# The multiplication by the roots on VectorE, the scaling of rows on GpSimd, and a new order of the work

## The edit

`weigh`, which multiplies the gated input by the roots, moves from GpSimd to VectorE, with the setting of the roots of the first token. `norm_x` and `norm_x1`, which scale the rows in the two normalisations, move from VectorE to GpSimd; the semaphores that they raise change their names with them, and one wait is added. The order of the calls on all five engines is laid out anew. On GpSimd, each scaling now stands behind its inverse root.

```diff
-            def norm_x(kt, i):                       # VectorE
-                sub = SUB0[kt] + i
-                v.wait_ge(s["g_rs"], sub + 1)
-                src = xs[i] if kt == 0 else xt[sub % 2]
-                v.tensor_scalar(out=xn[:, i, :], in0=src[:], scalar1=stat[:, 8 + i:9 + i], scalar2=None, op0=ALU.mult).then_inc(s["d_xn"], 1)
...
-            def norm_x1(m, i):                       # VectorE
...
+            def weigh(n):                            # VectorE
+                i = 2 * (n % 2)
+                v.wait_ge(s["a_sr"], n // 2 + 1)
...
+                v.wait_ge(s["d_ti"], n + 1)
+                v.tensor_tensor(out=thi[n % 3][:], in0=thi[n % 3][:], in1=a2[:, i:i + 2, :], op=ALU.mult).then_inc(s["d_mu"], 1)
+
             def scan(n, j):
                 if j == 0:
-                    v.wait_ge(s["g_mu"], n + 1)
+                    v.wait_ge(s["d_mu"], n + 1)
...
-            def weigh(n):                            # GpSimd
-                i = 2 * (n % 2)
-                g.wait_ge(s["a_sr"], n // 2 + 1)
-                g.wait_ge(s["d_ti"], n + 1)
...
-                g.tensor_tensor(out=thi[n % 3][:], in0=thi[n % 3][:], in1=a2[:, i:i + 2, :], op=ALU.mult).then_inc(s["g_mu"], 1)
+            def norm_x(kt, i):                       # GpSimd
+                sub = SUB0[kt] + i
+                g.wait_ge(s["g_rs"], sub + 1)
+                src = xs[i] if kt == 0 else xt[sub % 2]
+                g.tensor_scalar(out=xn[:, i, :], in0=src[:], scalar1=stat[:, 8 + i:9 + i], scalar2=None, op0=ALU.mult).then_inc(s["g_xn"], 1)
+
+            def norm_x1(m, i):                       # GpSimd
+                g.wait_ge(s["g_rs"], 33 + 4 * m + i + 1)
+                if m > 0 and i == 0:
+                    g.wait_ge(s["p_t2"], 8 * m)
+                g.tensor_scalar(out=xn2[:, i, :], in0=x1b[m % 2][i][:], scalar1=stat[:, 20 + i:21 + i], scalar2=None, op0=ALU.mult).then_inc(s["g_xn2"], 1)
...
                 if q >= 2:
-                    e.wait_ge(s["d_xn"], 4 + q - 1)   # SyncE, load_xt: the buffer of the rows before
+                    e.wait_ge(s["g_xn"], 4 + q - 1)
...
             load_ident()                             # GpSimd's list
-            for k in range(0, 4):
-                rstd_x(0, k, 1)
+            rstd_x(0, 0, 1)
+            norm_x(0, 0)
+            rstd_x(0, 1, 1)
+            norm_x(0, 1)
+            rstd_x(0, 2, 1)
+            norm_x(0, 2)
+            rstd_x(0, 3, 1)
+            norm_x(0, 3)
             load_x(0)
             load_x(1)
...
             rstd_x(1, 0, 2)
+            norm_x(1, 0)
+            norm_x(1, 1)
             load_gb(0)
             load_gb(1)
...
             rstd_x(2, 0, 1)
-            weigh(0)
-            weigh(1)
+            norm_x(2, 0)
             keep_state(0)
             keep_state(1)
```

More of the change, by code:

```diff
@@ L503, in tensor @@
             u_half(0, 3, 0)
+            gates(7, 0)
             u_half(0, 3, 1)
[L505 to L510, removed]
+            for k in range(0, 3):
+                transpose(4, k)
+            gates(7, 1)
+            for k in range(3, 8):
                 transpose(4, k)
@@ L529, in tensor @@
             gate_b(0, 5)
+            branch_b(0, 4)
+            gate_b(0, 6)
             for k in range(0, 3):
@@ L560, in tensor @@
                 pool_win(1, k)
+            gates(9, 1)
+            pool_win(1, 3)
+            pool_win(1, 4)
             project_x(11, 0)
-            for k in range(3, 7):
+            for k in range(5, 8):
                 pool_win(1, k)
+            gate_b(1, 1)
             project_x(11, 1)
@@ L665, in tensor @@
             branch_b(2, 7)
-            for k in range(0, 3):
+            gate_b(3, 1)
+            pool_win(3, 0)
+            project_x(19, 0)
+            for k in range(1, 5):
+                pool_win(3, k)
+            project_x(19, 1)
+            for k in range(5, 8):
                 pool_win(3, k)
             gates(18, 0)
[L669 to L675, removed]
+            project_y(16, 0)
+            project_y(16, 1)
             branch_b(3, 0)
@@ L843, in tensor @@
             gate_a(3, 5)
-            for k in range(0, 8):
-                transpose2(0, k)
-            mix_out(1, 3, 0)
-            mix_out(1, 3, 1)
             branch_a(3, 4)
             gate_a(3, 6)
+            mix_out(0, 2, 1)
+            mix_out(0, 3, 0)
+            mix_out(0, 3, 1)
+            mix_out(1, 0, 0)
+            mix_out(1, 0, 1)
+            mix_out(1, 1, 0)
             branch_a(3, 5)
@@ L857, in tensor @@
             mix_out(2, 1, 0)
+            branch_a(3, 6)
+            for k in range(0, 8):
+                transpose2(1, k)
             mix_out(2, 1, 1)
-            branch_a(3, 7)
             mix_out(2, 2, 0)
             mix_out(2, 2, 1)
+            branch_a(3, 7)
             mix_out(2, 3, 0)
@@ L867, in tensor @@
             mix_out(3, 1, 1)
-            for k in range(0, 8):
-                transpose2(2, k)
             mix_out(3, 2, 0)
             mix_out(3, 2, 1)
+            transpose2(2, 0)
+            transpose2(2, 1)
             mix_out(3, 3, 0)
+            transpose2(2, 2)
+            transpose2(2, 3)
             mix_out(3, 3, 1)
-            for k in range(0, 4):
+            for k in range(4, 8):
+                transpose2(2, k)
+            for k in range(0, 12):
                 up(0, k)
-            for k in range(0, 8):
+            for k in range(0, 3):
                 transpose2(3, k)
-            for k in range(4, 32):
+            up(0, 12)
+            for k in range(3, 6):
+                transpose2(3, k)
+            up(0, 13)
+            transpose2(3, 6)
+            up(0, 14)
+            transpose2(3, 7)
+            for k in range(15, 32):
                 up(0, k)
@@ L1129, in scalar @@
             squares(2)
+            squares(3)
+            roots(3)
             evict_mg(6)
-            squares(3)
+            tanh_gate(4, 0)
             evict_mg(8)
-            roots(3)
+            square_x(3, 2)
+            evict_x(6, 0)
             evict_mg(10)
-            square_x(3, 2)
-            tanh_gate(4, 0)
+            evict_x(6, 1)
+            square_x(3, 3)
             evict_mg(12)
-            square_x(3, 3)
             tanh_gate(4, 1)
@@ L1141, in scalar @@
             decay(4)
-            evict_x(6, 0)
-            evict_x(6, 1)
             evict_u(-1, 0, 0)
-            for k in range(0, 4):
+            evict_hT(3, 0)
+            tanh_gate(5, 0)
+            for k in range(1, 4):
                 evict_hT(3, k)
-            tanh_gate(5, 0)
+            evict_x(7, 0)
+            tanh_gate(5, 1)
+            decay(5)
+            evict_x(7, 1)
             square_x(4, 0)
-            evict_x(7, 0)
-            evict_x(7, 1)
+            squares(4)
@@ L1151, in scalar @@
             evict_u(-1, 0, 1)
             square_x(4, 1)
+            squares(5)
+            tanh_b(0, 0)
+            roots(5)
             evict_u(0, 0, 0)
+            tanh_b(0, 1)
             evict_u(0, 0, 1)
+            tanh_gate(6, 0)
             evict_u(0, 1, 0)
             evict_u(0, 1, 1)
+            tanh_gate(6, 1)
+            square_x(4, 2)
             evict_u(0, 2, 0)
-            square_x(4, 2)
+            square_x(4, 3)
             evict_u(0, 2, 1)
-            square_x(4, 3)
+            decay(6)
@@ L1295, in scalar @@
             evict_pool(2, 2)
+            tanh_gate(13, 1)
             evict_pool(2, 4)
-            evict_x(16, 1)
+            decay(13)
+            evict_u(3, 0, 0)
+            squares(12)
             evict_pool(2, 6)
+            evict_u(3, 0, 1)
+            squares(13)
+            tanh_gate(14, 0)
+            roots(13)
             evict_u(3, 1, 0)
             evict_u(3, 1, 1)
+            evict_x(16, 0)
             evict_u(3, 2, 0)
+            evict_x(16, 1)
             evict_u(3, 2, 1)
@@ L1347, in scalar @@
             tanh_b(3, 4)
-            gelu(16, 0)
+            evict_x(20, 0)
+            evict_x(20, 1)
+            tanh_gate(19, 0)
+            tanh_gate(19, 1)
+            decay(19)
             tanh_b(3, 5)
-            gelu(16, 1)
-            tanh_gate(19, 0)
+            squares(18)
             tanh_b(3, 6)
+            squares(19)
             evict_x(21, 0)
+            roots(19)
             evict_x(21, 1)
             tanh_b(3, 7)
-            tanh_gate(19, 1)
-            decay(19)
             gelu(17, 0)
             gelu(17, 1)
-            squares(18)
-            squares(19)
             tanh_gate(20, 0)
-            roots(19)
             evict_x(22, 0)
@@ L1393, in scalar @@
             tanh_gate(23, 0)
-            gelu(23, 0)
-            gelu(23, 1)
             tanh_gate(23, 1)
@@ L1432, in scalar @@
             evict_x(28, 0)
+            tanh_gate(27, 0)
             evict_x(28, 1)
-            gelu(26, 0)
-            tanh_gate(27, 0)
             tanh_a(1, 3)
@@ L1462, in scalar @@
             gelu(28, 1)
-            gelu(29, 0)
```

(425 more changed lines are left out.)

1002 lines of the change are left out of this document (446 added, 556 removed).

## What the kernel has to compute

```python
h = rmsnorm(x, norm_mix_g) * (1.0 + sc1) + sh1
x_rnn, y_rnn, u_pool, g_a, g_b = split(h @ w_in)
xr = causal_conv(x_rnn, conv_w, conv_b)
# rg_lru: h_t = a_t h_{t-1} + sqrt(1 - a_t^2) (i_t x_t)
r = sigmoid(block_diag(xr, w_rg_a) + b_rg_a); i = sigmoid(block_diag(xr, w_rg_x) + b_rg_x)
log_a = -C_RG * r * softplus(a_param); a = exp(log_a)
mult = where(first token, 1.0, sqrt(-expm1(2.0 * log_a)))
hr = associative_scan(a, xr * i * mult)
branch_a = (gelu(y_rnn) * hr) @ w_branch_a
branch_b = multiscale_pool(u_pool, ...) @ w_branch_b
x = x + gt1 * ((sigmoid(g_a) * branch_a + sigmoid(g_b) * branch_b) @ w_out)
h = rmsnorm(x, norm_mlp_g) * (1.0 + sc2) + sh2
x = x + gt2 * (square(relu(h @ w_up)) @ w_down)
return rmsnorm(x, final_g)
# x: 4 x 4096 x 1024 float32; w_in: 1024 x 5120; w_up: 1024 x 4096
```

## Baseline

| | |
|---|---|
| median of 3 runs | 1176.73 us |
| the profiled execution, its own time | 1175.86 us |
| its span on the slowest core (core 4) | 1174.2 us |
| spans of the eight cores | 1164.5 to 1174.2 us |
| TensorE busy | 1061.2 us, 90% |
| VectorE busy | 643.3 us, 55% |
| ScalarE busy | 643.1 us, 55% |
| GpSimd busy | 212.7 us, 18% |

### One profiled run, no edit

One profiled execution on the slowest core, in us unless ns is written; L12 is line 12 of the kernel. 1 busy time (PEld: TensorE's weight loads), 2 busy tenths in 40 slices (PEclk: granted clock), 3 DMA queues, 4 the chain that ended last, 5 costly groups with the idle time before them and its releaser, 6 DMA issues.

```text
span 1174.2 us, 16376 instructions; the slowest of 8 cores (1164.5 to 1174.2 us)
## 1 busy us (share of the span) xinstructions
PE 1061.2 (90%) x5154; PEld 494.7 (42%) x5256; DVE 643.3 (55%) x916; ACT 643.1 (55%) x954; POOL 212.7 (18%) x291
## 2 busy tenths in 40 slices
PE   0467899999899997898989999999999999999997
PEld 0233344444444443343434445444444444444443
DVE  4577956698978788899977987003101310130022
ACT  3268788887657587768565245640462056107610
POOL 1313312243304444304221111000000000000000
PEclk9978999999999999998999999999999999999999
DMA  9999243158999899959974989802001200110111
GB/s 281 222 187 193 83 161 126 55 114 189 220 193 174 170 171 163 141 136 52 84 111 131 273 272 297 270 36 72 37 1 37 90 18 1 72 54 19 36 46 63
DMA packets 62739, 148.29 MB, mean 126 GB/s; under 512 B 6848, under 2 KB 22592, under 8 KB 61120
## 3 DMA queue, kind: packets, MB, share of 16 engines
q1 hardware_dynamic: 38336, 111.79, 31.6%
q0 software_dynamic: 24320, 35.46, 25.5%
HBM read 157.52 MB, written 41.95 MB: 170 GB/s over the span
## 4 chain that ended last, share of the span: by engine, by line
PE 71%; issue 8%; DVE 7%; ACT 6%; DMA 6%; POOL 2%; SPq 1%; DVEq 0%; ACTq 0%; POOLq 0%
PE ps L226 50%; PE ps L414 19%; DMA xt<-xin 3%; DMA ada<-w_adaT 2%; DVE xr L1821 2%; DMA w_x<-w_in 1%; POOL thi L2612 1%; DVE thi L1854 1%; DVE thi L1844 1%; DVE xr L1831 1%; PE ps L237 1%; DVE xn L1798 1%; ACT xr L951 1%; ACT a L984 1%; ACT thr L964 0%
## 5 line engine op out<-in xcount | busy, mean ns | idle before, releaser
L226 PE MATMUL ps<-h2T,wup 128*128 128x512 bf16 x1003 | 220.7, 379 | 1.1
L414 PE MATMUL ps<-wdn,ff 128*128 128x512 bf16 x1003 | 220.4, 379 | 1.1
L1950 DVE TENSOR_TENSOR ps<-ps,gtb 128x512 f32<-128x512 f32 x32 | 22.4, 700 | 331.6 <-PE ps L414 331.6
L414 PEld LDWEIGHTS ps<-wdn,ff 128*128 128x128 bf16 x1024 | 100.2, 98 | 120.8
L226 PEld LDWEIGHTS ps<-h2T,wup 128*128 128x128 bf16 x1024 | 100.1, 98 | 120.6
L1821 DVE SCALAR_TENSOR_TENSOR xr<-ps,vecs,xr 128x511 f32<-128x511 f32 (+2 forms) x192 | 131.8, 740 | 17.4 <-ACT xr L951 17.2
L1062 ACT ACTIVATE junk<-x1r 128x1024 bf16<-128x1024 f32 x16 | 16.9, 1057 | 206.5 <-DVE x1r L1954 206.5
L1854 DVE TENSOR_TENSOR_SCAN thi<-thr,hst,thi 128x512 f32<-128x512 f32 x64 | 96.3, 1533 | 19.0 <-POOL thi L2612 19.0
L1044 ACT ACTIVATE ps<-ps 128x512 f32<-128x512 f32 x128 | 74.5, 582 | 54.5 <-PE ps L226 54.4
L2575 POOL TENSOR_SCALAR stat<-stat 128x1 f32<-128x1 f32 (+1 forms) x47 | 13.4, 285 | 497.2 <-ACT junk L1062 322.7
L2612 POOL TENSOR_TENSOR thi<-thi,a 128x1024 f32<-128x1024 f32 x32 | 78.6, 2464 | 112.9 <-ACT a L984 111.3
(11 more groups left out here) (142 smaller groups left out, 1469.8 us busy)
## 6 DMA issues: line engine op xcount, KB each, us to landing
wTb<-w_adaT SPq DMA_DIRECT2D x32, 512.0 KB, 9.6
xt<-xin SPq DMA_DIRECT2D x29, 512.0 KB, 5.7
ada<-w_adaT SPq DMA_DIRECT2D x16, 512.0 KB, 17.9
q_up<-w_up POOLq DMA_DIRECT2D x32, 256.0 KB, 13.6
q_dn<-w_dn POOLq DMA_DIRECT2D x32, 256.0 KB, 19.8
x1b<-xin SPq DMA_DIRECT2D x16, 512.0 KB, 8.9
wup<-q_up SPq DMA_DIRECT2D x8, 1024.0 KB, 15.0
q_x<-x1b SPq DMA_DIRECT2D x16, 512.0 KB, 13.2
```

The costliest lines, as they stand in the source:

```text
L226: ins = pe.matmul(ps[b][:, lo:hi], lhsT=l, rhs=r_, start=(i == 0), stop=(i == len(pairs) - 1))
L414: ins = pe.matmul(ps[b][:, :], lhsT=ff[(32 * m + n) % NRING][:, i * P:(i + 1) * P], rhs=wdn[q][:, j, hs], start=(n == 0), stop=(n == 31))
L1950: v.tensor_tensor(out=ps[b][:, :], in0=ps[b][:, :], in1=gtb2[:, hs], op=ALU.mult).then_inc(s["d_o1"], 1)
```

## A guess before measuring

TensorE was taken as the limit after the first 100 us, its idle time as winnable: about 1 us lost at the start, 5 to 10 won, 1 to 2 lost, 1176.7 - 6 = 1171 us; predicted 1170, between 1156 and 1187.

## On the chip

Slower: a run takes 1.1% more time than it did.

The changed kernel took 1187.3 us (median of 4 runs, 1186.32 to 1189.33), the kernel before 1175.91 us (median of 4 runs). The ratio is 1.0107, with a 95% interval of 1.0087 to 1.0128: slower by about 1%, some 12 us. Some executions are slow, with a lower granted clock on one die or both (one of the four of the kernel before took 1298.09 us): the medians here are over all executions, the ratios and their intervals over the fast ones alone.

What follows compares the result with a forecast made beforehand.

Steps and rivals of the forecast that it cites:

- 5 to 10 us won: TensorE's idle time between 60 and 500 us: 5 to 10 us won from shorter scan chains and the new order.
- 2 to 3 us lost: About 1 us lost at the start, and 1 to 2 us lost to VectorE's fuller stretch.
- the price of one scaling: Row scaling on GpSimd: estimated at 1.5 us, between VectorE's 0.75 us and GpSimd's two-input 2.46 us.
- The delay per row set: Scaling on GpSimd behind its inverse root: each row set ready about 0.4 us later.
- The saved hand-over: Scaling follows the inverse root on its own engine, GpSimd, which saves a hand-over of some 0.4 us.
- Its waits for scaled rows: TensorE waited three times, 38.2 us in all, 31.4 for the first rows; to grow by about 1 us together.
- The multiplication by the roots on VectorE: 32 multiplications, priced at VectorE's 1228 ns for the product with the gelu, add about 39 us to VectorE.
- The stretch that was feared: VectorE, 300 to 650 us: about 22 multiplications add 27 us, only part fits its idle time, its queue becomes the limit.
- The forecast's slower way by that queue: Strongest way to a slower end: VectorE's queue limits between 300 and 650 us; 1186 us, no chance of its own given.
- shorter scan chains: Chain from roots to scan loses about 1.2 us of work and two hand-overs each time.
- VectorE's total hardly move: Over the kernel: multiplications add about 39 us to VectorE, normalisations that leave it were 37 us.

## Afterwards

### Why the prediction was wrong

The forecast was a gain of 6 us, to 1170 us, between 1156 and 1187 (its parts, 5 to 10 us won and 2 to 3 us lost, come to 2 to 8). The kernel took 1187.3 us, slower by 1.07%, some 12 us.

**The main cause is the row scaling of the first normalisation on GpSimd.** With both kinds of scaling put back on VectorE, and all else of the change kept, the kernel took 1168.48 us instead of 1187.3; with only the 33 scalings of the first normalisation put back, 1171.04 us. Put on GpSimd alone in the old kernel, the scalings of both normalisations made it slower by 4.2%, to 1228.59 us.

**The step that failed is the price of one scaling.** It was set between VectorE's 0.75 us and the 2.46 us that GpSimd takes for a multiplication of two f32 tensors, at 1.5 us, as if an operation with one tensor input had to cost less than one with two. In the kernel after it measured 2.83 us at the shortest and 3.13 us in the mean of the first normalisation's 29 later row sets, over the upper bound (count; ns shortest/median/longest; first and last start; below it the 16 of the second normalisation):

```profile
L2591 POOL TENSOR_SCALAR xn<-xt,stat x29: 2832/2883/4623, 59.1 to 322.1; 128x1024 bf16<-128x1024 f32 x29
```
```profile
L2597 POOL TENSOR_SCALAR xn<-x1b,stat x16: 2843/2850/2852, 655.6 to 750.4; 128x1024 bf16<-128x1024 f32 x16
```

The Trainium skill's page "GPSIMD Engine Reference", section "Engine selection", calls one-input elementwise work on GpSimd "roughly line-rate"; this trace disagrees, with 2.85 us against VectorE's 0.75 for the same 1024 elements, and the measurement decides.

**The delay per row set was therefore far too small.** It was put at 0.4 us. The inverse root is mostly taken for two row sets at once, and the two scalings behind it follow each other. The chain of the kernel after shows one such pair and what it ended at (start us, us, what):

```profile
169.51 0.20 POOL stat L2560
169.75 0.10 issue
169.85 0.73 POOL stat L2563
170.62 0.09 issue
170.74 6.19 POOL xn L2591 x2
176.93 0.24 issue
177.17 1.44 PE ps L237 x12
```

From the end of the inverse root (169.85 + 0.73 = 170.58) to the end of the second scaling (176.93) pass 6.35 us. In the chain of the kernel before, one such root ended at 143.82, and its scaling on VectorE began at 144.59 and took 0.76 us:

```profile
143.12 0.70 POOL stat L2578
144.19 0.40 issue
144.59 0.76 DVE xn L1798
```

The saved hand-over was real (0.16 us instead of 0.77), but two scalings of 0.75 us on VectorE and that hand-over come to about 2.3 us, an estimate from these rows, so a pair ends some 4 us later. That the price makes this delay, more than the place in GpSimd's queue, is read from this chain; no run changed the one without the other. TensorE needs all row sets of a tile before it transposes the tile, and the next input rows are loaded only when a scaling has freed their buffer.

**What this did to TensorE.** Its waits for scaled rows were expected to grow by about 1 us; they grew from 38.2 to 59.5 us. With the scalings back on VectorE they were 43.4 us. It also ran slower: from 120 to 320 us the mean granted clock was 0.93 instead of 0.99 (a part of that stretch at 1.2 in place of 2.4 GHz), and 0.97 with the scalings back. That cost less than the waits: TensorE's busy time in the transposes rose from 24.4 to 27.4 us and in the first projection on the prefix from 58.9 to 65.8 us, but its total over the whole span only from 1061.2 to 1067.6 us, and it is 1065.8 us with the scalings back.

**Most of the rest of the forecast held.** The multiplication by the roots on VectorE was priced at 1.23 us and measured 1.22. The stretch that was feared, VectorE's fuller queue from 300 to 650 us, did not become a limit: in these 350 us VectorE was busy 292.05 us after and 291.95 us before, and TensorE 335.56 us instead of 326.52. The forecast's slower way by that queue ended at 1186 us; that the kernel came out so close to it, by another way, is chance. A gain of 5 to 10 us from shorter scan chains and the new order was forecast. With the multiplication alone moved, the kernel took 1175.53 us against 1177.23 (ratio 0.9969); with the new order too, and the scalings left on VectorE, 1168.48 us (ratio 0.9915, some 10 us, with an interval of 6 to 14). So the gain was there, in about that size, and the scalings took back about twice as much. The new order was not timed by itself; its share is what is left of this gain beside the multiplication's.

**One thing was missed on the good side.** The forecast had VectorE's total hardly move. VectorE's own instructions became faster once GpSimd no longer multiplied beside them. In the changed kernel 64 scans went from 1533 to 1326 ns, 32 merges from 930 to 682 and 32 gated inputs from 1392 to 1215, some 27 us together, and the 28 small corrections at the tile borders (`xr<-xr,hc`) from 451 to 201 ns, 7 us more; with the multiplication alone moved and no scalings on GpSimd, a scan took 1270 ns. That is most of why VectorE's total fell from 643.3 to 606.7 us although 38 us of multiplications came to it and only 35 us of scalings left.

### What to carry to other kernels

Before work is moved to an engine that looks idle, time that very operation there, in its shape and types; a bound taken from another operation of that engine can be wrong on the cheap side. Here GpSimd was busy 18% of the time, and a move to it still cost some 20 us, because each row set passes through its queue on the way to TensorE. A change of two halves should be timed by halves: this one hid a gain of some 10 us behind a loss of some 20.

### What the runs showed of the hardware

GpSimd took longer to scale 1024 f32 elements in each of 128 rows by one number per row into bf16 (2850 ns) than to multiply two f32 tensors of that shape (2464 ns). Whether the type of the output or the scalar operand costs the time was not tried.

GpSimd and VectorE hold each other up. From the timeline of the kernel after, VectorE and GpSimd (start us, us, engine, line):

```profile
13.03 1.22 DVE L1800 SCALAR_TENSOR_TENSOR ada<-ada,srow 128x1024 f32<-128x1024 f32 x1
...
15.34 2.85 POOL L2591 TENSOR_SCALAR xn<-xs,stat 128x1024 bf16<-128x1024 f32 x1 [0.18 <-POOL stat L2563]
15.51 2.02 DVE L1800 SCALAR_TENSOR_TENSOR ada<-ada,srow 128x1024 f32<-128x1024 f32 x1 [1.25 <-DMA ada<-w_adaT]
...
17.46 1.21 DVE L1800 SCALAR_TENSOR_TENSOR ada<-ada,srow 128x1024 f32<-128x1024 f32 x1
...
19.74 2.85 POOL L2591 TENSOR_SCALAR xn<-xs,stat 128x1024 bf16<-128x1024 f32 x1 [0.18 <-POOL stat L2563]
20.52 1.41 DVE L1800 SCALAR_TENSOR_TENSOR ada<-ada,srow 128x1024 f32<-128x1024 f32 x1 [1.84 <-DMA ada<-w_adaT]
...
24.70 2.85 POOL L2591 TENSOR_SCALAR xn<-xs,stat 128x1024 bf16<-128x1024 f32 x1 [0.18 <-POOL stat L2563]
25.21 1.69 DVE L1800 SCALAR_TENSOR_TENSOR ada<-ada,srow 128x1024 f32<-128x1024 f32 x1 [2.13 <-DMA ada<-w_adaT]
```

The same instruction, with two inputs in SBUF, takes 1.22 us alone, and 2.02, 1.41 and 1.69 us when it begins 0.17, 0.78 and 0.51 us after a scaling on GpSimd. Whenever it began, it ended 2.19 or 2.20 us after the scaling's start (17.53 - 15.34, 21.93 - 19.74, 26.90 - 24.70). So these rows speak for a wait and against sharing: it is as if the instruction stood until about 0.97 us after the scaling's start and then took its usual 1.22 us. The rest of the scaling did not hold up VectorE: the next such instruction ran beside it in 1.21 us. The Trainium skill's page "SBUF — State Buffer", section "Who interferes with whom", states that such an instruction contends with one of GpSimd that reads SBUF, and that the two do not share but exclude each other, the order of issue deciding which one waits. The trace agrees, with these rows and with the scans at 1533 and 1270 ns. What it adds is that the wait ended well before the scaling's recorded end at 2.85 us (times of GpSimd are rough).

The other way round, the scalings of the first normalisation took up to 4.62 us where VectorE worked on two inputs in SBUF beside them. The 16 of the second, beside which VectorE mostly read one of its inputs from PSUM, all took 2.84 or 2.85 us. So 2.85 us is the price of a scaling here, and what the mean of 3.13 us has above it goes with VectorE's work.
